# Inverting 64x64 triangular blocks: first level with all transposed copies ahead of the plain ones, one masked copy per group, one transfer count per group

### Which function is being tuned?

```python
strict = idx[:, None] > idx[None, :]
L = jnp.where(strict, jnp.einsum('bhncd,bhnsd->bhncs', kb, k) * decay, 0.0)
eye = jnp.eye(CHUNK, dtype=jnp.float32)
T = lax.linalg.triangular_solve(eye + L, jnp.broadcast_to(eye, L.shape),
                                left_side=True, lower=True, unit_diagonal=True)
```

### What was edited?

The counter `moved` becomes one semaphore per group. DVE first makes all the groups' `inv_t`; then, group by group, it waits for that group's pair of DMAs alone and makes `inv` with one masked copy, which writes the identity wherever the new constant mask `not_first` is set, where there were a multiplication, a wait and an addition. PE waits before job 2 for all the transposed inverses and for the first group's `inv`, and each following job for one group more. The new mask takes its room in the constants from `strict` and `strict_T`, which now overlap.

```diff
--- before.py
+++ after.py
@@ -92,8 +92,8 @@
     wide = lambda ms: two(np.concatenate(list(ms), axis=1))
 
     parts["level"] = wide([m for s in range(6) for m in (lower[s], upper[s], lower[s])])
-    parts["strict"] = wide([c < r, c > r])
-    parts["strict_T"] = wide([c > r, c < r])
+    parts["not_first"] = two(1 - (lower[0] | upper[0]))
+    parts["strict"] = wide([c < r, c > r, c < r])
     parts["incl_T"] = wide([c >= r, c <= r])
     parts["chunk_carry"] = np.broadcast_to((np.arange(S) % CH) != 0, (P, S))
 
@@ -134,6 +134,8 @@
         where[n] = (at, a.shape[1])
         at += a.shape[1]
     where["neg_causal"] = (where["band"][0] + P, P)
+    where["strict_T"] = (where["strict"][0] + CH, 2 * CH)
+    where["strict"] = (where["strict"][0], 2 * CH)
     return where, at
 
 
@@ -921,17 +923,12 @@
 
     def mask(lv, flip):
 
-        return spread_out(level[:, lv, flip:flip + dirs, :].bitcast(U32))
-
-    def ones(lv, flip):
-
-        return spread_out(level[:, lv, flip:flip + dirs, :])
-
-    def spread_out(m):
-
+        m = level[:, lv, flip:flip + dirs, :].bitcast(U32)
         if dirs == 1:
             return m.broadcast_to([P, blocks, CH])
         return m.unsqueeze(2).broadcast_to([P, dirs, blocks // dirs, CH])
+
+    rest = M.c("not_first").bitcast(U32).unsqueeze(1).broadcast_to([P, blocks, CH])
 
     def view(ap):
 
@@ -944,7 +941,7 @@
         sb = lambda name, shape: buffer(nc, stack, name, shape)
         half = sb("half", [P, 2, blocks, CH])
         eye = M.c("ident2").unsqueeze(1).broadcast_to([P, blocks, CH])
-        with phase(nc, moved=0, eyes=0, lt_ready=0, t_ready=0, masked=0, inv_ready=0, half_copied=0, made=0, product_used=0, dve=0,
+        with phase(nc, moved=groups, eyes=0, lt_ready=0, t_ready=0, inv_ready=0, half_copied=0, made=0, product_used=0, dve=0,
                    **side.SEMAPHORES) as (block, s):
             side.attach(s)
             steps = 5 * groups + 2
@@ -957,9 +954,10 @@
             def _(sp):
                 for g in range(groups):
                     for (_, here), (_, there) in zip(*here_there):
-                        sp.dma_start(inv[there, g], lower[here, g]).then_inc(s["moved"], 16)
+                        sp.dma_start(inv[there, g], lower[here, g]).then_inc(s["moved"][g], 16)
                 side.load(sp)
-                sp.wait_ge(s["moved"], 32 * groups)
+                for g in range(groups):
+                    sp.wait_ge(s["moved"][g], 32)
 
             @block.tensor
             def _(pe):
@@ -981,7 +979,8 @@
                         pe.wait_ge(s["half_copied"], old + 1)
                     if old == 0:
                         pe.wait_ge(s["t_ready"], groups)
-                        pe.wait_ge(s["inv_ready"], groups)
+                    if 0 <= old < groups:
+                        pe.wait_ge(s["inv_ready"], old + 1)
                     if old >= 2:
                         pe.wait_ge(s["product_used"], old - 1)
                     for b in range(blocks):
@@ -1018,10 +1017,9 @@
                     dve.wait_ge(s["lt_ready"], g + 1)
                     own.step(nc.vector.copy_predicated(view(inv_t[:, g]), mask(0, 1), view(bank(4 + g % 2))))
                     dve.sem_inc(s["t_ready"], 1)
-                    dve.wait_ge(s["moved"], 32 * groups)
-                    nc.vector.tensor_tensor(view(inv[:, g]), view(inv[:, g]), ones(0, 0), ALU.mult).then_inc(s["masked"], 1)
-                    dve.wait_ge(s["masked"], g + 1)
-                    nc.vector.tensor_tensor(inv[:, g], inv[:, g], eye, ALU.add).then_inc(s["inv_ready"], 1)
+                for g in range(groups):
+                    dve.wait_ge(s["moved"][g], 32)
+                    nc.vector.copy_predicated(inv[:, g], rest, eye).then_inc(s["inv_ready"], 1)
                 for job in range(5 * groups):
                     lv, g = 1 + job // groups, job % groups
                     dve.wait_ge(s["made"], job + 3)
```

### What did one profiled run look like?

The page is one execution under the profiler, slowest core; times in us unless marked ns, Lnnn a source line. Parts: engine busy times, 40 slices in busy tenths (PEclk is TensorE's granted clock), DMA queues, the critical chain, the costliest instruction groups (busy, mean ns, idle before and its releaser), DMA issues. The chain is left out here.

```text
span 2547.2 us, 44008 instructions
## 1 busy us (share of the span) xinstructions
PE 2242.9 (88%) x18641; PEld 1169.4 (46%) x18641; DVE 967.8 (38%) x1768; ACT 464.3 (18%) x912; POOL 230.3 (9%) x181
## 2 busy tenths in 40 slices
PE   7989978879898998887898977879879979999998
PEld 3543436634363343763444533567644444444442
DVE  1157685332026767533233551454332251111112
ACT  1021431120102142111222332412110110000000
POOL 0111300000020310000004520400000000000000
PEclk9989999989998999998999988989989989999999
DMA  4134011021315300102101001110104549999997
GB/s 158 61 141 165 9 46 36 19 83 33 104 52 188 126 18 29 36 19 91 68 17 67 34 33 54 56 47 21 39 34 140 233 174 406 421 422 422 422 422 311
DMA packets 65238, 334.92 MB, mean 131 GB/s; under 512 B 7712, under 2 KB 11296, under 8 KB 36256
## 3 DMA queue, kind: packets, MB, share of 16 engines
q1 hardware_dynamic: 65056, 332.32, 34.2%
HBM read 322.06 MB, written 5.77 MB: 129 GB/s over the span
## 5 line engine op out<-in xcount | busy, mean ns | idle before, releaser
L420 PE MATMUL ps<-store,side_ring 128*128 128x512 f32 x784 | 396.6, 629 | 15.9 <-DMA side_ring<-in_w_rwkv 6.6
L2419 PE MATMUL ps<-expert_ring,xe 128*64 128x512 f32 x1024 | 223.2, 593 | 2.8 <-DVE back L2528 1.7
L420 PEld LDWEIGHTS ps<-store,side_ring 128*128 128x128 f32 x784 | 136.5, 194 | 171.2 <-issue 147.7
L333 PE MATMUL ps<-store,side_ring 128*128 128x512 f32 x384 | 168.2, 601 | 1.9 <-DVE store L299 1.9
L2419 PEld LDWEIGHTS ps<-expert_ring,xe 128*64 128x64 f32 x1024 | 73.0, 137 | 149.5 <-issue 147.4
L420 PE MATMUL ps<-store 128*128 128x512 f32 x224 | 115.2, 648 | 17.4 <-DMA store<-in_w_merge 16.8
L333 PEld LDWEIGHTS ps<-store,side_ring 128*128 128x128 f32 x384 | 74.0, 193 | 94.8 <-issue 92.3
L2447 PE MATMUL ps<-expert_ring,store 128*64 128x512 f32 x512 | 111.6, 594 | 1.4 <-DVE store L2504 1.4
L1504 PE MATMUL ps<-store,weight_ring 128*128 128x512 f32 x256 | 110.7, 593 | 1.9 <-DVE store L299 1.9
L2476 ACT ACTIVATE store<-ps 128x1024 f32<-128x1024 f32 x16 | 16.4, 1024 | 417.5 <-PE ps L2419 417.5
L509 POOL TENSOR_TENSOR attn_z<-attn_z,tables 128x512 f32<-128x512 f32 (+1 forms) x24 | 37.6, 1569 | 570.3 <-PE ps L498 568.2
(11 more groups left out here) (426 smaller groups left out, 3838.2 us busy)
## 6 DMA issues: line engine op xcount, KB each, us to landing
expert_ring<-in_w_expert SPq DMA_DIRECT2D x192, 1024.0 KB, 16.4
mixed<-in_w_ada SPq DMA_DIRECT2D x24, 1024.0 KB, 4.8
side_ring<-in_w_attn SPq DMA_DIRECT2D x32, 512.0 KB, 3.7
side_ring<-in_w_rwkv SPq DMA_DIRECT2D x20, 512.0 KB, 4.4
weight_ring<-in_ple_gate SPq DMA_DIRECT2D x16, 512.0 KB, 4.2
store<-in_w_merge SPq DMA_DIRECT2D x14, 512.0 KB, 3.7
side_ring<-in_w_conv SPq DMA_DIRECT2D x12, 512.0 KB, 3.5
chosen<-in_w_o SPq DMA_DIRECT2D x8, 512.0 KB, 5.7
```

Of the source, the lines that this page charges most:

```text
L333: last = nc.tensor.matmul(ps[:, u, :], ring[:, u, k, :], src[:, k, :], start=(k == 0), stop=(k == kt - 1))
L420: ins = self.nc.tensor.matmul(self.ps[:, self.banks[j % banks], :], self.ring[:, j % self.slots, k, :], self.src[:, k, :], start=(k == 0), ...
L2419: last = nc.tensor.matmul(ps[w, 2 * ep + half, :], xe[:, ep, k, :], ring[:, unit % SLOTS, k2, S * half:S * half + S], start=(k == 0), stop ...
```

### How long did it take before?

| what | value |
|---|---|
| time, median of 3 runs | 2558.03 us (2557.32 to 2561.3) |
| the profiled execution's own time | 2548.97 us |
| span of its profile | 2547.2 us |
| granted TensorE clock, mean | 0.944 |
| PE busy | 2242.9 us, 88% |
| DVE busy | 967.8 us, 38% |
| 411 to 426 us (level 0, first layer) | PE 7.49, DVE 7.05 us busy, clock 0.77 |
| 1034.7 to 1049.3 us (level 0, second layer) | PE 7.52, DVE 7.04 us busy, clock 0.77 |
| 1647 to 1678 us (level 0, second block) | PE 15.60, DVE 16.46 us busy, clock 0.72 |

### Did it help?

Run time stayed within half a per cent, down by 0.44%.

The changed kernel takes 2545.86 us (median of 5 runs, 2542.27 to 2547.77) against 2557.32 us before (5 runs); the ratio is 0.9956, 95% interval 0.9943 to 0.9970, about 11.5 us less. That is faster, by about 0.6 of what was forecast, and at the slow edge of the range.

A forecast was written before the change was run, and what follows sets the result against it. The prediction took VectorE's chain to bound the kernel at level 0. Job 2 earlier by 2 x 3.1 + 13.1 = 19.3 us took 2557.32 us to a forecast 2539 us, 2533 to 2546 in 8 of 10 cases.

The forecast's parts named there:

- That the transposed copies and TensorE's transposes would move out from behind the transfers: Level 0 of each inversion: copies and transposes run while transfers fly; on the path three times, within the 19.3 us.
- That halving VectorE's passes would count: Level 0: two VectorE passes per group, 0.56 us each (0.69 in the second block), become one, on the path.
- That the side weights would be the new wait: Before job 2: side weights land at 421.1 and 1663.6, so job 2 starts near 422.4 and 1664.8.
- The product behind that wait: One side projection product between job 1 and job 2, taken at 1.13 us at either place.
- The issue of the side weights: Behind the transfers of `inv`, taken at 417.45 and 1659.22, with landing 3.6 and 4.4 us later.
- The steps after job 2 should shift as a block: Rest of each inversion: loads and buffers follow TensorE, so the 3.1 and 13.1 us gains carry through.
- the low clock behind that idle time: Second block: clock 0.72 through some 62 us of jobs costs 24 us, giving 2563 us; slower: 0.02.

### Why was the prediction wrong in size?

The forecast was 2539 us, 19.3 us less than before: job 2 of each inversion (TensorE's first job that reads `inv`) 3.1 us earlier in the two layers and 13.1 us in the second block, and everything behind it shifted as a block. The kernel got faster by 11.5 us.

- **That the transposed copies and TensorE's transposes would move out from behind the transfers, and that this lies on the path: right.** With that order alone, each group waiting for its own transfers, and the old multiplication and addition per group, the kernel took 2547.04 us, ratio 0.9959 to the kernel before, 10.5 us less, which is within the noise the whole gain. That is the main cause of the faster time. How much of it the separate transfer counts bring was not tested.
- **That halving VectorE's passes would count: wrong beside the order.** The masked copy alone, in the old order, brought 4 to 6 us (2552.18 us, ratio 0.9977); beside the new order it brought nothing that can be measured. VectorE's second pass then no longer holds job 2: in the first layer it was through at 422.7 us, with TensorE's wait ending at 422.84, and in the second block it ran on to 1675.03, beside jobs that need only the groups already made.
- **That the side weights would be the new wait: right, and counted in the forecast.** These weights belong to the side projection and are issued behind the transfers of `inv`. TensorE stood idle 4.78, 4.53 and 5.03 us for them. With the first side tile's transfer issued ahead of the transfers of `inv`, the changed kernel took 2525.79 us, ratio 0.9877 to before, 20 us less than without; the same edit in the kernel before made it 4 to 5 us slower (ratio 1.0019). So the change made this wait the limit.
- **The product behind that wait: mis-sized.** The sum took 1.13 us, read where it had no wait ahead of it; with the clock at 0.50 in the first layer it took 2.08, and 2.07 and 2.08 in the other two, 2.8 us more in all.
- **The issue of the side weights: mis-sized.** It was taken at the old distance from the start of the stage. Before, it came 5.21, 5.22 and 11.06 us after the first issue; after, 6.13, 5.88 and 12.51, together 3.0 us later. The wait then ended 3.4, 3.4 and 4.0 us behind the issue, 0.2 to 0.4 us sooner than taken, and the sum was itself rounded up: weights at 421.1 and a product of 1.13 us give 422.2, not 422.4. Job 2 came 1.8, 2.0 and 11.3 us earlier, 15.1 us instead of 19.3.
- **"The steps after job 2 should shift as a block": this is the step that failed.** From job 2 to their end the three inversions took 2.4, 0.9 and 2.2 us longer than before, 5.5 us in all. Most of it goes with the granted clock: 0.84 over the 13.6 us from job 2 on in the first layer, where it had been 1.00, and by estimate (1 - 0.84) x 13.6 = 2.2 us; 0.96 over 13.8 us and 0.92 over 14.95 us in the other two give 0.6 and 1.2 us, some 4 us together. In the kernel with the side weights issued first, 3.8 of the 5.5 us are gone. The other 1.6 us or so remain there; in the second block TensorE waited 3.8 us for VectorE's hand-overs between levels after the change, and 4.7 with the weights first, where it had waited 3.0 before, and the rest is open. So the inversions became 15.1 - 5.5 = 9.6 us shorter; 1.3 us more came from the stage behind the third one, which no edit touches and which took 96.4 to 99.3 us in the executions profiled; that part is luck.

The prediction had named the low clock behind that idle time as the way to a slower kernel, at 24 us for a clock of 0.72 through 62 us of jobs in the second block. The 62 us are wrong: from job 2 to TensorE's last product these jobs took 116 us before (1677.93 to 1793.5), so that a clock of 0.72 through all of them would cost 45 us by the same sum. The mechanism was there, at a fraction of either price: in the first layer TensorE was back at 1.00 from 431.5 us on. With 2.8 us in the three products and some 4 us behind them, by that estimate, it belonged in the sum, not in a tail. 0.50 is 1.2 GHz of 2.4. The Trainium skill, page "TensorE: Matmul & The Clock Gate", section "Part 1: The HAM clock gate (the "warmup" mystery)", says that a gate halves the array's clock after it was idle and lets it up again when it is busy; this trace agrees, with 0.97 in the stretch up to the end of the idle 4.78 us and 0.50 in the 4.1 us behind it.

Taking the wait away by moving the product instead of the weights (no side product before the sixth job is done) gave 2534.17 us, ratio 0.9904, 8 us short of moving the weights: without products in between, TensorE waited 5.7 us in the first layer for VectorE's hand-overs between levels, where it waits 2.0 us in the changed kernel and 0.8 with the weights moved.

### What carries over to other kernels?

When a chain is taken off the path, look at what the in-order engine meets next, and when its data are issued: here a filler product, which cost nothing as long as the old wait hid it, became the wait, and behind the change one transfer issued earlier was worth more than the change itself (20 us against 11.5). Here TensorE paid twice for each wait: 4.5 to 5.0 us of idle time, and a product of 2.08 us behind it that had taken 1.13. So ask of every duration in a sum whether a new wait will stand ahead of it. And test the parts of a change alone: of two parts that each help (the order 10.5 us, the masked copy 4 to 6), the second may add nothing.

### What did the hardware show unexpectedly?

In all four kernels with the new order the eight DMA issues of `inv` took longer in both layers, 5.65 to 6.20 us, against 4.98 to 5.02 in the four with the old order. In the changed kernel's first layer it is a single one:

```profile
418.66 1.51 SPq L957 DMA_DIRECT2D inv<-raw  x1
```

The others took 0.51 to 0.61 us. In the new order most of VectorE's copies of level 0 run beside the issues in the layers, in the old one a single one does. But VectorE's copies can't be the whole cause: in the second block the kernel before also has a long issue among its sixteen, at a time when VectorE had been idle since 1650.4:

```profile
1651.92 1.50 SPq L960 DMA_DIRECT2D inverses<-matrices  x1
```

The changed kernel has two there, of 1.86 and 1.69 us. The cause is open. The longer issues pushed the side weights back by 0.7 to 0.9 us in the layers and by 1.4 us in the second block.
